# The next layer's first weight loads wait for this layer's expert rows

## What was changed

Three waits of SyncE, on the three transfers that read the expert rows of the layer before, move from behind the loads of the input and output projection to ahead of the layer's first load. They act in the second layer alone. Nothing else differs.

```diff
+                for t in range(NT):
+                    if l:
+                        wait(y_loaded[t], l - 1, 1)
                 load_mod(0)
                 load_mod(1)
                 load_slot(0, 1, [(slot[0][:, :, POOL:SLOT_COLS], cols(w_in, c0, c0 + 2 * CONV, 0, KD)),
...
                 load_slot(3, 1, [(slot[3][:, 0:h2, :], cols(w_out, 0, SLOT_COLS, 0, h2)),
                                  (slot[3][:, h2:KD, :], cols(w_out, 0, SLOT_COLS, h2, KD))])
 
-                for t in range(NT):
-                    if l:
-                        wait(y_loaded[t], l - 1, 1)
                 sp.dma_start(tail_w, cols(w_out, SLOT_COLS, D, 0, KD)).then_inc(tail_loaded.sem, 16)
```

## What the kernel has to compute

```python
mod_lat = silu_c @ w_mod[l] + b_mod[l]          # w_mod: (2, 1024, 6144)
...
shift1, scale1, gate1, shift2, scale2, gate2 = jnp.split(mod[:, None, :].astype(x.dtype), 6, axis=-1)
u = x * (1 + scale1) + shift1
y, k, v = token_mixer(u, p, lam_init, rope, ctx_kv)   # starts with u @ w_in
x = layer_norm(ALPHA * x + gate1 * y, p['ln1_g'], p['ln1_b'])
u = x * (1 + scale2) + shift2
x = layer_norm(ALPHA * x + gate2 * hier_moe(u, p), p['ln2_g'], p['ln2_b'])
...
# hier_moe: 2 of 32 experts for each token
h = jax.nn.silu(jnp.einsum('nd,edf->nef', t, p['w_gate'])) * jnp.einsum('nd,edf->nef', t, p['w_up'])
y = jnp.einsum('nef,efd->nd', h * comb[:, :, None].astype(h.dtype), p['w_down'])
```

## Where the time went without the edit

| | before |
|---|---|
| time, median of 3 runs | 1229.54 us (1228.16 to 1229.93) |
| profiled execution, its time | 1227.59 us |
| profiled execution, its span | 1225.6 us |
| TensorE busy | 943.7 us (77%) |
| mean granted clock of TensorE | 0.931 |
| first modulation weights of layer 2, first issue | 563.97 us |
| the two modulation products of layer 2 on TensorE | 615.15 to 625.68 us |
| first matmul of layer 2's input projection | 628.67 us |
| moved by all DMA engines, 588 to 600 us | 401 GB/s |

### One profiled run, no edit

One profiled execution on the slowest core, in us unless ns is written; L12 is line 12 of the kernel. 1 busy time (PEld: TensorE's weight loads), 2 busy tenths in 40 slices (PEclk: granted clock), 3 DMA queues, 4 the chain that ended last, 5 costly groups with the idle time before them and its releaser, 6 DMA issues.

```text
span 1225.6 us, 14815 instructions
## 1 busy us (share of the span) xinstructions
PE 943.7 (77%) x5304; PEld 539.7 (44%) x5304; DVE 369.5 (30%) x890; ACT 240.2 (20%) x587; POOL 182.9 (15%) x222
## 2 busy tenths in 40 slices
PE   2699988975897777775499998896588777777643
PEld 1256456533444444442245646552344444444322
DVE  0128544154211111110545836216321111111142
ACT  1110057032100000101140016505010100000014
POOL 4000000002232222222120000000132222222200
PEclk8799989987999999998699998998799999999976
DMA  9962447021899999997778235520299999998521
GB/s 348 394 241 98 166 160 309 11 93 71 322 415 415 415 414 413 412 402 274 303 250 332 100 109 215 212 103 11 70 403 413 417 416 413 411 413 353 227 104 51
DMA packets 85166, 327.87 MB, mean 268 GB/s; under 512 B 14009, under 2 KB 18391, under 8 KB 66305
## 3 DMA queue, kind: packets, MB, share of 16 engines
q1 hardware_dynamic: 69264, 300.44, 62.0%
q0 software_dynamic: 14992, 20.58, 4.8%
q10 hardware_dynamic: 864, 6.29, 1.3%
HBM read 328.27 MB, written 24.12 MB: 288 GB/s over the span
## 4 chain that ended last, share of the span: by engine, by line
PE 54%; DMA 30%; DVE 6%; SPq 4%; ACT 3%; issue 2%; ACTq 0%; POOL 0%; POOLq 0%; DVEq 0%
DMA ring<-in_w_down 25%; PE ps L713 12%; PE ps L951 10%; PE ps L893 7%; PE ps L968 5%; PE ps L716 3%; PE ps L678 3%; SPq L483 2%; DMA arena<-y_pairs 2%; PE ps L875 2%; PE ps L880 2%; DMA ring<-in_w_mod 2%; PE ps L941 1%; PE ps L815 1%; PE ps L903 1%
## 5 line engine op out<-in xcount | busy, mean ns | idle before, releaser
L951 PE MATMUL ps<-ring,tail 128*64 128x256 f32 x2240 | 260.2, 385 | 61.5 <-DMA ring<-in_w_down 60.6
L951 PEld LDWEIGHTS ps<-ring,tail 128*64 128x64 f32 x2240 | 174.2, 138 | 171.6 <-issue 110.4
L713 PE MATMUL ps<-uT,ring 128*128 128x384 f32 x448 | 151.4, 496 | 3.3 <-DMA ring<-in_w_in 1.7
L1583 DVE TENSOR_TENSOR arena<-arena,ps 128x128 f32<-128x128 f32 x70 | 20.1, 288 | 419.5 <-ACT arena L1207 419.5
L968 PE MATMUL ps<-ring,krow 128*64 128x512 f32 x560 | 135.6, 605 | 3.8 <-DVE krow L1588 3.8
L601 POOL DMA_INDIRECT y_pairs<-tail,row_idx x64 | 64.7, 1010 | 370.1 <-PE ps L941 334.8
L1207 ACT ACTIVATE arena<-ps 128x128 f32<-128x128 f32 x70 | 19.4, 278 | 502.8 <-PE ps L951 502.8
L713 PEld LDWEIGHTS ps<-uT,ring 128*128 128x128 f32 x448 | 86.2, 194 | 60.8 <-issue 4.7
L594 POOL DMA_INDIRECT arena<-u_rows,row_idx x68 | 69.1, 1016 | 39.8 <-issue 30.3
L1335 DVE SCALAR_TENSOR_TENSOR arena<-arena,dw 128x414 f32<-128x414 f32 x118 | 67.6, 643 | 0.0
L678 PE MATMUL ps<-ring,sT 128*32 128x384 f32 x512 | 47.7, 528 | 22.0 <-DMA ring<-in_w_mod 22.0
(11 more groups left out here) (240 smaller groups left out, 892.5 us busy)
## 6 DMA issues: line engine op xcount, KB each, us to landing
ring<-in_w_gate SPq DMA_DIRECT2D x70, 1024.0 KB, 13.4
ring<-in_w_up SPq DMA_DIRECT2D x70, 1024.0 KB, 16.7
ring<-in_w_down SPq DMA_DIRECT2D x70, 1024.0 KB, 23.7
ring<-in_w_mod SPq DMA_DIRECT2D x32, 1536.0 KB, 10.8
ring<-in_w_in SPq DMA_DIRECT2D x8, 1536.0 KB, 18.1
ring<-in_w_out SPq DMA_DIRECT2D x4, 1536.0 KB, 19.0
arena<-y_pairs ACTq DMA_DIRECT2D x6, 1024.0 KB, 8.5
ring<-in_w_in SPq DMA_DIRECT2D x2, 2048.0 KB, 11.1
```

The source lines that it names most:

```text
L713: last = mm(ps[:, n % 4, 0:T], slot[s][:, k, c:c + P], uT[:, k, :], start=(k == 0), stop=(k == KD - 1))
L951: last = mm(ps[W * half:W * (half + 1), i % 2, 0:2 * P].rearrange("p (j f) -> p j f", j=2), xc[:, i % 2, k, :], gate_up_w[s][:, :, k, half ...
```

## Measured

About level: a run takes 0.27% more time than it did.

| | before | changed |
|---|---|---|
| time, median of 17 runs each, timed side by side | 1227.31 us (1225.47 to 1229.93) | 1230.74 us (1229.01 to 1235.0) |
| ratio to before, 95% interval | | 1.0027 (1.0018 to 1.0035) |
| profiled execution, its time | 1227.59 us | 1230.08 us |
| profiled execution, its span | 1225.6 us | 1228.1 us |

The change makes the kernel slower by 0.27%, about 3.3 us by the ratio and 3.4 us by the medians. The three runs of before that stand in the first table are among the 17; their median lies 2.2 us above that of all 17.

A forecast was written before the change was run, and what follows sets the result against it. The prediction took a chain of transfers and TensorE as the bound: 9.5 us gained, about 10.6 given back, perhaps another 0.5 at the projection. It forecast 1231.0 us, 1226.5 to 1235.0 in 8 of 10 cases.

The forecast's parts named there:

- The mechanism was the forecast one: Layer boundary: without competing weight loads the rows return about 9.5 us sooner, but the weights start at 585, not 564.
- net loss: Boundary chain: gains 9.5 us, gives back about 10.6, and perhaps another 0.5 us at the projection.
- The expert rows come back 9.5 us sooner: Store and reads at the layer boundary: rows back near 585, about 9.5 us sooner, without the weights on the DMA engines.
- The normalisation ends at 605.7: Before the second layer's first modulation product: normalisation ends near 605.7 instead of 615.2.
- Slots 2 and 3 land at 618 to 621, after 33 to 36 us: Second half of the second layer's modulation weights: lands at 618 to 621, the 12.6 MB starting at 585.
- The lower end: Modulation weight loading: 12.6 MB at 401 GB/s take 31.4 us, some 33 with the start.
- The upper end: Modulation weight loading: about 36 us, from the first layer's start, 43.4 us with 2.6 MB of other input ahead.
- TensorE idles about 8 us and the second product takes 7.25 us: Second modulation product: about 8 us idle before it, then 7.25 us at a lowered clock against 5.3, ending near 626.8.
- The projection starts at a lower clock, another 0.5 us: Projection after the second modulation product: may start at a lower clock too, costing another 0.5 us.
- Later stages keep the shift: After the projection: stages bound by TensorE and by transfers starting when it frees the slots, so the shift stays.
- A faster way to the end: the weights stream at 413 GB/s and the clock holds: Strongest opposing case at the boundary: second product ends at 622.6, kernel takes 1226.5 us; no separate chance given.

## Looking back

### Why the prediction was right, and which terms were off

The prediction said 1231.0 us, 1.5 us above the time it started from, most likely within 0.2% of it, and gave slower by more a chance of 0.37. Measured was 1230.74 us, but beside 1227.31 us of the kernel before in the runs at its side: 0.27% slower, 3.3 us. The mechanism was the forecast one, and the net loss was more than twice as large. That the forecast time lies within 0.3 us of the measured one is luck in part: the three runs it started from lay 2.2 us above the median of all 17, and this made up for a net loss put too small.

The main cause is that the next layer's modulation weights come too late. Holding them back left the DMA engines at 10 GB/s between 564 and 576 us, where the kernel before moved 340 GB/s. The second half of the weights landed at 622.6 us, and TensorE, ready since 610.1, waited 12.67 us; before, it did not wait there. With the same wait placed behind the loads of the first half of the weights (6.3 MB), this gap disappeared and the kernel took 1224.92 us against 1229.19 of the kernel before, a ratio of 0.9970 (0.9958 to 0.9982), where the change has 1.0027.

Point by point:

- *The expert rows come back 9.5 us sooner.* Right. The last store took 2.12 us instead of 6.07 and the reads 9.20 instead of 14.45; the rows were back at 585.0 as forecast, 9.2 us sooner when counted from the store. The kernel's own last layer, where nothing is loaded beside them, had shown these durations beforehand.
- *The normalisation ends at 605.7.* Right: the first product began at 604.7.
- *Slots 2 and 3 land at 618 to 621, after 33 to 36 us.* Too early: 622.6, 37.4 us after the first issue. The lower end counted 12.6 MB at 401 GB/s and left out 1.0 MB of small parameters that GpSimd's queue loads from 614 on. With those held back the weights landed 2.1 us sooner, 35.2 us after their first issue, and the kernel's ratio was 1.0007 instead of 1.0027. Holding back the input projection's weights instead, which are queued behind, moved the landing by 0.7 us and the time not at all. These two do not make up the whole 4.4 us above the lower end; the rest stays open. The upper end was taken from the first layer's start, where the same small parameters are loaded beside the weights (issued from 16.38 us on in the trace of before); it contained them without saying so and came closer.
- *TensorE idles about 8 us and the second product takes 7.25 us.* Both too small: 12.67 us, since the weights came later, and 8.2 us, with the granted clock at 0.50 from the product's start at 622.8 to 628. The second product ended at 631.0 instead of 626.8, against 625.68 before.
- *The projection starts at a lower clock, another 0.5 us.* Wrong in sign. In the traces its first block (64 matmuls) took 20.88 us in the changed kernel and 22.60 in the kernel before, where the granted clock fell to 0.50 shortly after its start. This gave back 1.7 us.
- *Later stages keep the shift.* Nearly. Counted from the last store, the projection's first block ends 3.6 us later than before, and the output projection begins 2.6 us later (211.8 against 209.2). That 1 us is given back in the attention stage; the traces show it, and no run tested why.
- *A faster way to the end: the weights stream at 413 GB/s and the clock holds.* The weights did not stream faster. With 18 matmuls of constants put into TensorE's wait the clock held, the second product took 5.4 us, and the kernel took 1229.3 us beside 1228.8 of before (ratio 1.0001, 0.9991 to 1.0011): even so the change wins nothing, since the late weights alone use up what the earlier rows bring.

The whole sum, counted from the issue of the last store: the first product 10.2 us sooner; the wait of 12.67 us in front of the second, which begins 2.5 us later than before; 2.9 us more for the second product at the lower clock, so that the projection starts 5.3 us later; 1.7 us less for its first block. That is 3.6 us there, of which the span shows 2.5 and the medians 3.4.

Between the kernel before and the change lies another form: with the weights held only until the stores have landed, they start 10 us sooner than with the change (2.3 us after the last store's issue instead of 12.5), but the reads' 3.1 MB pass beside them, TensorE still waits 4.3 us, and the kernel took 1227.85 us beside 1229.19 of before (ratio 0.9986, 0.9976 to 0.9996).

### What to carry to other kernels

Holding a prefetch back for an urgent small transfer helps only as far as the held bytes still land before their use: take the held bytes, and all that other queues load in that time, over the measured rate, and compare with the work that lies between. Where that doesn't fit, hold back only the part that is used last. And look for the transfer's time with nothing beside it elsewhere in the same trace; here the last layer gave it to within 0.3 us.

### What the runs showed of the hardware

The granted clock of TensorE stayed at half for over 5 us after the wait. In stretches of 2 us of the changed kernel (columns as above):

```profile
614.00:616.00 2.00, 0.00 (x0) 0.00 (x0) 1.45 (x1) 0.20 (x1) 1.92 (x4) 0.67 1.03 401
...
622.00:624.00 2.00, 1.23 (x8) 0.45 (x12) 0.00 (x0) 0.00 (x0) 0.00 (x0) 0.50 1.13 311
624.00:626.00 2.00, 2.00 (x20) 0.73 (x16) 0.00 (x0) 0.00 (x0) 0.00 (x0) 0.50 1.02 214
626.00:628.00 2.00, 2.00 (x20) 0.75 (x16) 0.00 (x0) 0.00 (x0) 0.00 (x0) 0.50 1.05 380
628.00:630.00 2.00, 2.00 (x28) 0.75 (x24) 0.00 (x0) 0.00 (x0) 0.00 (x0) 0.92 1.09 354
```

TensorE had been idle since 610.1; the clock fell from 1.00 (2.4 GHz) to 0.50 (1.2 GHz) between 614 and 616, and with matmuls back from 622.77 on it rose only between 628 and 630. "TensorE: Matmul & The Clock Gate" of the Trainium skill says in Part 1 that the throttled state is the default and activity releases it; the trace agrees, with 0.50 in the gap and 0.92 from 628 to 630, when matmuls had come back.

Less expected is the kernel before, where the clock fell while TensorE was already at work again:

```profile
626.00:628.00 2.00, 0.78 (x6) 0.31 (x3) 1.27 (x6) 0.94 (x3) 2.00 (x5) 1.00 1.05 383
628.00:630.00 2.00, 1.33 (x4) 0.76 (x5) 2.00 (x7) 2.00 (x5) 2.00 (x4) 0.88 1.12 358
630.00:632.00 2.00, 2.00 (x5) 1.09 (x4) 0.24 (x2) 1.98 (x4) 1.89 (x3) 0.50 1.02 361
```

After a stretch with 0.78 and one with 1.33 us of work in 2 us, the clock is 0.50 in a stretch that is busy throughout. The changed kernel had 0.41 us of work in the like stretch (632 to 634) and kept 1.00 behind it. With 18 matmuls of constants put into TensorE's wait there was again 0.41 us of work in the stretch before the projection (630 to 632), and the same 2.79 us between the second product's end and the projection's start as in the changed kernel, and here the clock fell. First the changed kernel, then the one with the 18 matmuls:

```profile
632.00:634.00 2.00, 0.41 (x3) 0.26 (x2) 1.72 (x7) 1.36 (x4) 0.00 (x0) 1.00 1.04 403
634.00:636.00 2.00, 2.00 (x7) 1.17 (x7) 1.17 (x5) 2.00 (x6) 0.00 (x0) 1.00 1.03 401
```

```profile
632.00:634.00 2.00, 2.00 (x5) 1.04 (x4) 1.04 (x5) 2.00 (x5) 0.00 (x0) 0.54 1.03 397
```

So a short gap may or may not be paid with a slow start, and no run shows what decides it; the 1.7 us between the first blocks (20.88 and 22.57 to 22.60 us) is this difference.
